# Attention stage of the second block: the differential outputs' scaling moves from VectorE to ScalarE

**Trace summary.** One profiled execution on the slowest core, in us unless ns is written; L12 is line 12 of the kernel. 1 busy time (PEld: TensorE's weight loads), 2 busy tenths in 40 slices (PEclk: granted clock), 3 DMA queues, 4 the chain that ended last, 5 costly groups with the idle time before them and its releaser, 6 DMA issues. The chain is left out here.

```text
span 2762.6 us, 33125 instructions
## 1 busy us (share of the span) xinstructions
PE 2465.2 (89%) x12632; PEld 1982.1 (72%) x12632; DVE 1469.2 (53%) x2419; ACT 1215.0 (44%) x2472; POOL 608.6 (22%) x333
## 2 busy tenths in 40 slices
PE   6999787978999778958998989999989989899998
PEld 5866676757857667747785768888777857688886
DVE  1655657854755657855788433332247984333322
ACT  2446516753457417745645522221156455222210
POOL 2401305762402205742440100000024301000000
PEclk9999888988999889979998999999999989999999
DMA  3210028973200029962120112222221201122221
GB/s 137 81 46 1 3 91 324 357 258 111 74 31 1 32 85 344 359 226 77 62 77 1 69 66 92 92 92 91 67 91 62 77 1 69 61 92 92 97 94 54
DMA packets 54877, 285.56 MB, mean 103 GB/s; under 512 B 13120, under 2 KB 13120, under 8 KB 28608
## 3 DMA queue, kind: packets, MB, share of 16 engines
q1 hardware_dynamic: 45504, 266.65, 26.9%
q0 software_dynamic: 9216, 16.80, 1.6%
HBM read 275.02 MB, written 25.17 MB: 109 GB/s over the span
## 5 line engine op out<-in xcount | busy, mean ns | idle before, releaser
L191 ACT ACTIVATE weights_hi<-weights_raw 128x2048 fp32r<-128x2048 f32 (+5 forms) x136 | 241.0, 1774 | 649.0 <-PE ps L218 596.1
L205 DVE TENSOR_TENSOR weights_lo<-weights_raw,weights_hi 128x2048 fp32r<-128x2048 f32 (+3 forms) x79 | 170.6, 2160 | 543.2 <-ACT weights_hi L191 543.2
L205 POOL TENSOR_TENSOR weights_lo<-weights_raw,weights_hi 128x2048 fp32r<-128x2048 f32 (+4 forms) x57 | 253.4, 4448 | 885.8 <-ACT weights_hi L191 844.1
L216 PE MATMUL ps<-y2t_hi,weights_hi 128*128 128x512 f32 x704 | 278.8, 396 | 10.2 <-PEq L1802 10.2
L217 PE MATMUL ps<-y2t_lo,weights_hi 128*128 128x512 f32 x704 | 280.8, 399 | 0.0
L218 PE MATMUL ps<-y2t_hi,weights_lo 128*128 128x512 f32 x704 | 279.8, 397 | 0.0
L216 PE MATMUL ps<-weights_hi,attn_ht_hi 128*128 128x512 f32 (+2 forms) x576 | 206.1, 358 | 16.9 <-DVE attn_ht_lo L377 13.4
L217 PE MATMUL ps<-weights_lo,attn_ht_hi 128*128 128x512 f32 (+2 forms) x576 | 201.7, 350 | 0.0
L218 PE MATMUL ps<-weights_hi,attn_ht_lo 128*128 128x512 f32 (+2 forms) x576 | 201.4, 350 | 0.0
L216 PEld LDWEIGHTS ps<-y2t_hi,weights_hi 128*128 128x128 f32 x704 | 133.2, 189 | 43.9 <-DVE weights_lo L205 10.8
L217 PEld LDWEIGHTS ps<-y2t_lo,weights_hi 128*128 128x128 f32 x704 | 133.3, 189 | 32.7
(11 more groups left out here) (480 smaller groups left out, 5646.0 us busy)
## 6 DMA issues: line engine op xcount, KB each, us to landing
weights_raw<-in_stream SPq DMA_DIRECT2D x106, 1024.0 KB, 4.8
weights_raw<-in_expert_gu SPq DMA_DIRECT2D x34, 1024.0 KB, 9.4
expert_raw<-in_expert_gu SPq DMA_DIRECT2D x30, 1024.0 KB, 9.4
expert_raw<-in_expert_down SPq DMA_DIRECT2D x18, 1024.0 KB, 7.9
weights_raw<-in_expert_down SPq DMA_DIRECT2D x14, 1024.0 KB, 8.2
weights_raw<-in_stream SPq DMA_DIRECT2D x12, 960.0 KB, 4.7
weights_raw<-in_stream SPq DMA_DIRECT2D x8, 700.0 KB, 8.0
weights_raw<-in_stream SPq DMA_DIRECT2D x8, 584.0 KB, 4.0
```

What stands on the lines that cost most here:

```text
L191: self.nc.scalar.activation(self.split_tiles(u)[0][:, 0:n], self.env.raw[:, u % self.RAW, 0:n], ACT.Copy).then_inc(self.hi_ready, 1)
L205: eng.tensor_tensor(lo[:, 0:n], self.env.raw[:, u % self.RAW, 0:n], hi[:, 0:n].bitcast(F32), ALU.subtract).then_inc(self.lo_ready, 1)
L216: nc.tensor.matmul(out, a[0], b[0], start=start, stop=False, **more)
```

**Timings so far.**

| | us |
|---|---|
| median of 3 runs | 2762.6 (2760.65 to 2763.63) |
| the profiled execution, its own time | 2764.39 |
| its span in the trace | 2762.6 |
| whole span, busy | PE 2465.2, DVE 1469.2, ACT 1215.0, POOL 608.6 |
| 1449 to 1512, busy | PE 51.04, DVE 54.58, ACT 29.56; granted clock 0.78 |
| 1512 to 1555, busy | PE 40.31, DVE 23.40, ACT 32.27; granted clock 1.00 |
| 2222 to 2274, busy | PE 43.72, DVE 44.60, ACT 24.78; granted clock 0.78 |
| 2274 to 2312, busy | PE 36.44, DVE 19.06, ACT 28.40; granted clock 1.00 |

**Reference program.**

```python
def diff_attention(q1, q2, k1, k2, v, lam):
    ...
        def probs(qf, kf):
            qb = lax.dynamic_slice_in_dim(qf, start, Q_BLOCK, axis=2)
            s = jnp.einsum('bhqd,bhkd->bhqk', qb, kf).astype(jnp.float32) * scale
            return jax.nn.softmax(jnp.where(mask, s, -jnp.inf), axis=-1)

        a = probs(q1, k1) - lam * probs(q2, k2)
        return jnp.einsum('bhqk,bhkv->bhqv', a.astype(v.dtype), v)
...
diff = rms_norm(diff, diff_subln_g[l]) * (1.0 - lam_init)
```

**Patch.** The scaling by 1/total of a differential pair's output, with its store into `proj`, was a `tensor_scalar` of DVE at the end of its round. Now it is an `activation` of ACT (Copy with a scale of one number per partition) at the head of ACT's round, with waits for the output and for the merge, after which the reciprocal is known. DVE keeps the stores of the other pairs, with a wait that keeps their count in order.

```diff
                     if i >= 4:
                         j = i - 4
                         u = pairs[j]
-                        if u["merge"]:
-                            dve.wait_ge(out_ready, j + 1)
-                            v.tensor_scalar(u["dst"], ps[:, 6 + j % 2, 0:P], recip[:, j, 0:1], None, ALU.mult
-                                            ).then_inc(out_stored, 1)
-                        else:
+                        if not u["merge"]:
                             dve.wait_ge(exp_done, 2 * j + 2)
                             link(v.reciprocal(recip[:, j, :], total[:, j, :]))
                             dve.wait_ge(out_ready, j + 1)
+                            dve.wait_ge(out_stored, j)
                             v.tensor_tensor(by_head(u["dst"], 2), by_head(ps[:, 6 + j % 2, 0:2 * HD], 2),
                                             per_tile(recip[:, j, :], HD), ALU.mult).then_inc(out_stored, 1)
                     diff_end.vector(dve, i)
...
             def _(act):
                 for i in range(N + 2):
+                    if i >= 4 and pairs[i - 4]["merge"]:
+                        j = i - 4
+                        act.wait_ge(out_ready, j + 1)
+                        act.wait_ge(merged, merges[j])
+                        nc.scalar.activation(pairs[j]["dst"], ps[:, 6 + j % 2, 0:P], ACT.Copy, scale=recip[:, j, 0:1]
+                                             ).then_inc(out_stored, 1)
                     if i >= 2:
                         j = i - 2
                         nk = pairs[j]["nk"]
```

**After the run.** Run time stayed within half a per cent, down by 0.46%.

The changed kernel took 2748.93 us (median of 8 runs, 2744.42 to 2754.13); the kernel before took 2762.55 us (8 runs, 2758.22 to 2764.65). The ratio is 0.9954, with a 95% interval of 0.9943 to 0.9964: 13.6 us faster, 2.4 times the forecast gain and outside the range. The profiled execution after took 2747.10 us, with a span of 2745.3 us; that of before took 2764.39 us. The two traces are thus 17.3 us apart, 3.7 us more than the medians.

The account below looks back on a forecast made before the run. Two loops take turns as bound: VectorE's list, and the path through TensorE's transposes, ScalarE's copy and the output matmul. Three cycles at some 0.8 us plus 0.4 us give 2.8 us a layer, 5.6 us in both: 2757 us, range 2752 to 2762.

Parts of the forecast that it names:

- The store holds the next maximum back by 0.26 us, 8.3 us at most: VectorE's list, differential rounds: removing 32 stores, 16 a layer, each delaying the next maximum 0.26 us, gives at most 8.3 us.
- The stretch between two maxima that ends on TensorE stays at 3.8 us: First stretch of the cycle 1491.07 to 1504.94, up to the maximum at 1494.84: bound by TensorE, unchanged at 3.8 us.
- another, through ScalarE's copy, stays at 6.6 us: Last stretch of that cycle, to 1504.94: runs through the copy the output matmul at 1501.93 waits for, unchanged at 6.6 us.
- a cycle gives 0.3 us, or 1 us where the output matmul waits for the store, and 0.8 us in the mean: Differential rounds: VectorE's stretch falls from 3.5 to about 3.2 us; store waits reach 1.3 us; some 0.8 us a cycle.
- the cycle that was read: Four differential rounds before the change, 1491.07 to 1504.94, in three stretches; forecast to give about 0.3 us.
- In the three rounds that follow, 0.4 us, and little changes later: Rounds behind the three cycles give 0.4 us a layer; in later rounds TensorE is the bound and little changes.
- TensorE waits for the store 4.7 us, and cycles with such waits give about 1 us: First layer's attention stage: five waits total 4.7 us; cycles whose output matmul waits, up to 1.3 us at once, give about 1 us.
- ScalarE has room at the head of its round: ScalarE's copies wait 19.9 us for transposes, so it can take the store there, its output being already computed.
- The strongest rival: 32 stores at 0.35 us push ScalarE's copy and exponentials back: 11 us cost, 2768 us; chance of slower by over 0.2% 0.10.

**Why the prediction was wrong.**

The prediction had the direction right, and named the store's place in VectorE's list and TensorE's wait for the store as what gives time; it missed the size, because it took most stretches of a cycle as fixed and left the TensorE clock out of its sum. It forecast 2757 us with a range of 2752 to 2762 us, and 2748.9 us was measured: a gain of 13.6 us where 5.6 us had been forecast.

**Main cause, shown.** The direct part is the scaling store leaving VectorE's list, together with the earlier release of the output buffer. With the TensorE clock held at full rate by useless matmuls in its waits, the stage took 100.9 us before the change and 95.7 us after it, in both layers: 5.2 us a stage, 10.4 us in all. Of this the shorter list alone gives 3.5 to 4.1 us a stage (an unused operation of 0.35 us put back on VectorE took the stage from 95.7 to 99.8 us), and the early release 1.1 to 1.7 us (with ScalarE's store behind its exponentials the stage took 97.4 us). The rest of the gain goes with the clock: time at half clock fell from 28 us in each stage to 10 and 18 us in the trace. Filling the waits took 5.8 us off each stage before the change (106.7 to 100.9 us), and 1.3 and 4.1 us after it (97.0 and 99.8 to 95.7 us), so the half clock cost 4.5 and 1.7 us less. The two stages became 9.7 and 6.8 us shorter in that trace, 16.5 us together, so about 6 us stand beside the 10.4 us. In the median of 8 runs only about 3 us are left for it. How much the direct part gives while the clock moves is not shown: with the operation put back on VectorE and no matmuls added, the early release gave 3.3 us a stage, with as much half clock as before (31 against 28 us).

**"The store holds the next maximum back by 0.26 us, 8.3 us at most" (32 stores): the unit was right, the bound was not.** A cycle of four rounds at full clock went from 12.36 to 11.32 us, exactly four times 0.26 us. But the bound left out the early release and the clock, and the measured gain is above it.

**"The stretch between two maxima that ends on TensorE stays at 3.8 us, and another, through ScalarE's copy, stays at 6.6 us", so that a cycle gives 0.3 us, or 1 us where the output matmul waits for the store, and 0.8 us in the mean: this step failed.** The lengths were read from stretches in which the clock was in part at half, and were taken as fixed. In the cycle that was read, the 3.8 us did stay in the changed kernel's trace (3.9 us), and that stretch lay wholly at a granted clock of 0.50; but the 6.6 us became 5.8 us, and the cycle gave 1.0 us. The cycle ahead of it had a granted clock of 0.73 before the change and 0.90 after it, and went from 14.5 to 11.3 us, 3.2 us less. With the clock held at full rate on both sides the cycle that was read went from 12.6 to 11.6 us: all four stores counted, not one.

| us gained in a stage | forecast | measured, first and second layer | measured at full clock |
|---|---|---|---|
| first five rounds | 0 | 0.3, 0.3 | 0.3 |
| the three cycles of four rounds | 2.4 | 6.3, 6.2 | 3.1 |
| the three rounds that follow | 0.4 | 2.4, -0.4 | 1.4 |
| later rounds | 0 | 0.8, 0.8 | 0.5 |

So the sum failed in its cycles: 2.1 us each, in place of 0.8 us. About half of that is the four stores. The other half is there only where the clock is left alone, and less half clock and the earlier release are not separated in it; the prediction put the clock at nothing without a reason.

The half clock in turn came from waits: before the change TensorE was busy 2.6 and 2.5 us of two stretches of 4 us, and fell to 1.2 GHz in the second. With 26 useless matmuls a layer filling such waits in the unchanged kernel, the clock stayed at 2.4 GHz and the kernel took 2751.3 us, 11.4 us less with more work. The Trainium skill, "TensorE: Matmul & The Clock Gate", section "What's actually happening", says that the throttled state is the default and activity releases it. The traces agree with that: 0.87 in the stages before and 1.00 with the waits filled. The profile before the change already had this in it: a granted clock of 0.78 in the differential rounds, and 1.00 in the two later stretches, where TensorE was busy 94 and 96% of the time.

**"In the three rounds that follow, 0.4 us, and little changes later": the first half missed, the second held.** The three rounds gave 1.4 us at full clock, and between 2.4 us and a loss of 0.4 us where the clock was left alone; the second layer's stage had a spell of half clock there. Behind them 0.5 to 0.8 us came.

**"TensorE waits for the store 4.7 us, and cycles with such waits give about 1 us": at full clock those waits cost the cycles nothing.** In the unchanged kernel with filled waits TensorE still waited for the store in eight places, 4.5 us in all, and releasing the output early changed nothing in the three cycles (37.9 us either way). That a cycle at full clock did give 1.0 us is luck: it is the four stores. With the clock left alone the early release did count, 3.3 us a stage.

**"ScalarE has room at the head of its round": right as far as the times show.** The stores took 0.37 us each, and in the differential rounds TensorE has no wait for them. With VectorE's list as long as before and the clock held at full rate, the store on ScalarE made the stage 1.1 us shorter, not longer. The strongest rival, that 32 stores on ScalarE's path would cost 11 us, fell.

**What to carry to other kernels.**

A stretch read from a trace at half clock is not a fixed length. Before calling an engine the bound of a round, look at the granted clock of that very stretch; if it is 0.50 behind a stretch with waits, shortening the waits may bring the fast clock back and move the bound to another engine. Here both engines seemed to take turns as the bound, and at full clock it was VectorE alone in the differential rounds, so each operation taken off it counted in full there, while TensorE's own waits for the store cost nothing. To separate such effects, hold the clock with harmless matmuls in the waits of all kernels that are compared: stages then repeated within 0.02 us between the layers, where they had differed by up to 2.8 us. What is compared is then the kernels at full clock, and what the clock itself gives has to be read from runs without the extra matmuls.

**What the runs showed of the hardware.**

- Useless matmuls in TensorE's waits made the unchanged kernel faster: 2751.3 against 2762.7 us, with 604 in place of 552 matmul records a stage and the granted clock at 1.00 in place of 0.87.
- Short waits of TensorE went ahead of each fall to half clock. In the kernel before they were, for example, 1.12 and 2.18 us ahead of the first fall of the stage, and 0.81 and 0.77 us ahead of the third, which came within a further wait of 1.32 us. The half clock came four times in each of its stages and lasted some 7 us each time, over stretches in which TensorE was busy nearly without a break. In the changed kernel it came two and three times, also for some 7 us, but for between 3 and 4 us the first time. A stretch of 4 us with TensorE busy only 2.35 us stayed at full clock there, so such a stretch did not bring the fall each time.
- In the changed kernel the two layers' stages had 10 and 18 us at half clock in one execution, and its runs spread over 9.7 us where those of before spread over 6.4 us. That the clock causes this spread was not tested.
- ScalarE's copy of 128x128 out of PSUM took 366 ns with a scale per partition (16 of them) and 281 ns without one (6 of them), though into different tiles. The Trainium skill, "ScalarE: Activation LUTs", section "What ACT_TABLE_LOAD costs", gives about 93 ns for each such operand; the rows show about 85 ns.
